# A hybrid convolution and retention network: the order of gate evictions, key transposes and state copies, of weight loads, of last products and last transposes

### What does this kernel compute?

```python
def conv_mixer(h, ...):                 # layers 0 and 2
    a, b, g = split(h @ w_in, 3)        # 1024 -> 3 x 2048
    u = a * sigmoid(b)
    u = depthwise_conv(u, width 31) + dw_b
    u = silu(layer_norm(u))
    return (u * silu(g)) @ w_out        # 2048 -> 1024

def retention_mixer(h, ...):            # layers 1 and 3, 4 heads
    q, k, v, g = split(h @ w_in)        # per head 256, 256, 512, 512
    q, k = rope(q), rope(k)
    # both directions, chunks with decays, state 256 x 512 per direction
    o = scan_forward(q, k, v) + scan_backward(q, k, v)
    return (head_norm(o) * silu(g)) @ w_out, states

x = x + gate * mixer(rms_norm(x) * (1 + scale) + shift)
```

### What does the change do?

Six places. The output product of a convolution layer waits for channel tile 12, 13, 14 and 15 one after the other, where it waited for 15 at its start. In a retention head the key transposes of the first segment step are put ahead of the scores, and ScalarE copies the first two states after the gates and these key tiles. The last transposes of a retention layer and their eviction move into the tail. The load of the last head's output weights is issued after the two late quarters of the head before.

```diff
@@ tail (TensorE)
-            def tail(l, out):
+            def tail(l, out, last_zt=None):
                 for i, (ft, bi) in enumerate(STEPS):
                     out(ft, bi)
                     if i >= 3:
                         rms_sum(l + 1, *STEPS[i - 3])
+                    if i == 4 and last_zt is not None:
+                        last_zt()
@@ conv_o
                 q.wait_ge(cwo_in[ft], l)
+                q.wait_ge(dve_done, ("z", l, 12, bi))
+                for c in range(15):
+                    if c > 12:
+                        q.wait_ge(dve_done, ("z", l, c, bi))
+                    e.matmul(by_phase(po, bi), lhsT=wv[:, c, :], rhs=conv_out(c, bi), start=(c == 0), stop=False)
                 q.wait_ge(dve_done, ("z", l, 15, bi))
-                for c in range(15):
-                    e.matmul(by_phase(po, bi), lhsT=wv[:, c, :], rhs=conv_out(c, bi), start=(c == 0), stop=False)
@@ ret_zt
-                claim(("zt", l, h, r), ring=ALL)
+                claim(("zt", l, h, r), ring=TAIL if (h, r) == (H - 1, 4) else ALL)
@@ ret_layer (TensorE)
+                        for r in SEGK[s]:
+                            ret_kt(l, h, r)
                         ret_sc(l, h, SEGS[s])
                         ret_kv(l, h, 0, s)
                         ret_kv(l, h, 1, SEGB[s])
-                        for r in SEGK[s]:
-                            ret_kt(l, h, r)
...
                 mod_drain(4)
-                ret_zt(l, H - 1, 4)
-                tail(l, lambda ft, bi: ret_out(l, H - 1, ft, bi))
+                tail(l, lambda ft, bi: ret_out(l, H - 1, ft, bi), lambda: ret_zt(l, H - 1, 4))
@@ tail (ScalarE)
-            def tail(l):
+            def tail(l, last_z=None):
                 for i, (kt, bi) in enumerate(STEPS):
                     rms_square(l + 1, kt, bi)
+                    if i == 1 and last_z is not None:
+                        last_z()
@@ ret_layer (ScalarE)
                     ret_ks(l, h, 0)
                     ret_ks(l, h, 3)
-                    ret_state(l, h, 0, 0)
-                    ret_state(l, h, 1, 3)
                     for s in range(NSEG):
                         ret_gate(l, h, 2 * s)
                         ret_gate(l, h, 2 * s + 1)
...
                         for r in SEGK[s]:
                             ret_ks(l, h, r)
+                        if s == 0:
+                            ret_state(l, h, 0, 0)
+                            ret_state(l, h, 1, 3)
...
-                ret_z(l, H - 1, 4, j)
-                tail(l)
+                tail(l, lambda: ret_z(l, H - 1, 4, j))
@@ ret_layer (GpSimd)
                 mod_drain(14)
+                for c in (2, 3):
+                    ret_wo(l, j, 2, c)
+                    mod_drain(2)
                 q.wait_ge(pe_done, ("sc", l, 3, 4))
                 q.wait_ge(dve_done, ("qs", l, 3, 2))
                 e.dma_start(out=WO3...)
-                for c in (2, 3):
-                    ret_wo(l, j, 2, c)
-                    mod_drain(2)
                 mod_drain(6)
```

### What does the profiler show before the change?

How to read it: one execution, slowest core, us unless ns; L and a number is a source line. 1 busy time by engine, 2 the same in 40 slices (tenths; PEclk the granted TensorE clock), 3 DMA queues, 4 the chain that set the end, 5 groups by cost and what they waited for, 6 DMA issues and landing times.

```text
span 1803.7 us, 29134 instructions; the slowest of 8 cores (1784.2 to 1803.7 us)
## 1 busy us (share of the span) xinstructions
PE 1600.9 (89%) x9353; PEld 857.5 (48%) x9496; DVE 1030.1 (57%) x1872; ACT 840.2 (47%) x1603; POOL 156.0 (9%) x249
## 2 busy tenths in 40 slices
PE   1479999997999899898877999989899998989895
PEld 0145665453544445444433656644345554444442
DVE  2264544694356566664565545549726466656486
ACT  1622222675346634446363222257724655454644
POOL 2011110110000000001120111001100000010000
PEclk8789999998999999999888999999899999999998
DMA  9467775566026452645953766437600626365043
GB/s 178 121 99 122 131 118 103 87 106 117 1 35 176 78 133 41 128 103 112 173 82 56 130 119 118 83 74 118 122 20 1 160 67 145 74 119 127 36 118 117
DMA packets 134019, 182.44 MB, mean 101 GB/s; under 512 B 15472, under 2 KB 62576, under 8 KB 133360
## 3 DMA queue, kind: packets, MB, share of 16 engines
q0 software_dynamic: 58080, 92.29, 35.1%
q1 hardware_dynamic: 75792, 88.28, 15.4%
HBM read 203.32 MB, written 47.19 MB: 139 GB/s over the span
## 4 chain that ended last, share of the span: by engine, by line
PE 68%; DMA 9%; DVE 8%; ACT 6%; issue 5%; SPq 2%; POOL 0%; DVEq 0%; ACTq 0%; POOLq 0%
PE ps L421 13%; PE ps L506 11%; PE ps L486 8%; PE ps L432 7%; PE ps L497 6%; PE ps L582 5%; DMA ADA<-rwout 3%; PE ps L557 3%; DVE TF L1074 3%; DMA AR<-adaw 2%; DVE AR L1019 2%; PE ps L422 2%; PE ps L583 2%; PE ps L507 2%; PE ps L543 2%
## 5 line engine op out<-in xcount | busy, mean ns | idle before, releaser
L421 PE MATMUL ps<-HT,WA 128*128 128x512 bf16 (+1 forms) x1312 | 275.0, 351 | 37.9 <-ACT HT L679 23.4
L506 PE MATMUL ps<-WB,HT 128*128 128x512 bf16 x1087 | 275.1, 393 | 7.5 <-ACT AR L866 4.4
L1024 DVE SCALAR_TENSOR_TENSOR XT<-ps,MOD,XT 128x512 f32<-128x512 f32 (+1 forms) x240 | 152.3, 658 | 176.8 <-PE ps L583 85.9
L421 PEld LDWEIGHTS ps<-HT,WA 128*128 128x128 bf16 x1344 | 131.9, 100 | 152.2 <-issue 45.7
L979 DVE TENSOR_TENSOR WB<-ps,FST 128x512 bf16<-128x512 f32 (+1 forms) x96 | 57.7, 602 | 215.3 <-ACT FST L695 215.3
L506 PEld LDWEIGHTS ps<-WB,HT 128*128 128x128 bf16 x1120 | 111.2, 101 | 144.3 <-issue 27.2
L432 PE MATMUL ps<-AR 128*128 128x320 bf16 x1024 | 161.7, 302 | 6.6 <-DMA AR<-WB 6.6
L965 DVE TENSOR_TENSOR AR<-ID,ARF 128x1152 bf16<-128x1152 bf16 x128 | 164.8, 1351 | 1.9 <-issue 0.3
L486 PE MATMUL ps<-AR 128*128 128x512 bf16 (+1 forms) x720 | 142.7, 352 | 18.0 <-DVE AR L1019 17.4
L695 ACT ACTIVATE FST<-ps 128x512 f32<-128x512 f32 (+1 forms) x96 | 50.4, 526 | 229.9 <-PE ps L422 229.0
L476 PE MATMUL ps<-HT,WA 128*128 128x512 bf16 (+1 forms) x662 | 136.0, 343 | 3.0 <-ACT TB L760 0.9
(11 more groups left out here) (183 smaller groups left out, 2588.0 us busy)
## 6 DMA issues: line engine op xcount, KB each, us to landing
st<-FST SPq DMA_DIRECT2D x160, 256.0 KB, 3.2
WA<-cwin POOLq DMA_DIRECT2D x32, 512.0 KB, 7.6
WB<-rwvg POOLq DMA_DIRECT2D x16, 1024.0 KB, 12.2
AR<-WB SPq DMA_DIRECT2D x256, 45.0 KB, 4.4
WA<-cwin POOLq DMA_DIRECT2D x32, 256.0 KB, 5.1
AR<-cwout POOLq DMA_DIRECT2D x16, 512.0 KB, 6.0
WA<-rwqk POOLq DMA_DIRECT2D x32, 256.0 KB, 6.2
FST<-ext SPq DMA_DIRECT2D x16, 512.0 KB, 4.5
```

Of the source, the lines that this page charges most:

```text
L421: e.matmul(pa[:, :n], lhsT=WA[sl][:, w_, kt, :], rhs=HT[:, kt, t0:t0 + n], start=(kt == 0), stop=False)
L506: e.matmul(pv[:], lhsT=HT[:, kt, t * 128:(t + 1) * 128], rhs=wv[:, kt, :], start=(kt == 0), stop=False)
L1024: e.scalar_tensor_tensor(out=XT[:, ft, t0:t0 + n], in0=pbank(key)[:, :n], scalar=MODS[l][:, 16 + ft, cond_of(bi):cond_of(bi) + 1], in1=XT[ ...
```

### How long did it take before?

| what | value |
|---|---|
| time, median of 3 | 1800.45 us (1798.85 to 1840.43) |
| profiled execution | 1805.53 us, span of its slowest core 1803.7 us |
| spans of the eight cores | 1784.2 to 1803.7 us |
| PE busy | 1600.9 us (89%) |
| DVE busy | 1030.1 us (57%) |
| ACT busy | 840.2 us (47%) |
| chain that ended last, by engine | PE 68%, DMA 9%, DVE 8%, ACT 6%, issue 5% |

### What happened to the run time?

New time over old: 0.993, so faster.

| | before | after |
|---|---|---|
| time, median | 1800.32 us | 1786.39 us |
| ratio, with its 95% interval | | 0.993 (0.991 to 0.9949) |
| spans of the eight cores, profiled execution | 1784.2 to 1803.7 us | 1771.2 to 1783.2 us |

The kernel became 0.7% faster, about 13 us. 1780 us were forecast; the measured time lies inside the stated range of 1766 to 1796. Each kernel was timed several times with the kernel before beside it, and a ratio compares only the executions in which no half of the chip ran at a lower clock than the other, so it is not exactly the quotient of two medians given here.

The account below looks back on a forecast made before the run. The matrix engine (PE), busy 89% of the span, was taken to bound the kernel. Gains of 14, 6, 7 and 2 us sum to 29 us, less 9 us for late state updates: 1780 us, range 1766 to 1796.

Parts of the forecast that it names:

- Head starts: At eight retention head starts: 14 us gained, 3 us per middle head, 1 us per first head, nothing for last heads.
- Clock: Behind a head-start wait six products took 2.77 us at half clock, seven before it 1.67; part of the 14 us.
- Convolution output: First output tile of both convolution layers: fifteen of sixteen matmuls run inside PE's wait, 3.24 us a layer, 6 us gained.
- Output weights: Two late quarters no longer queue behind the 1 MB tile: the longest wait, 7.7 us, mostly goes, 7 us gained.
- Last transposes: In the last layer a 2.9 us wait goes, 2 us gained after ACT's later squares; layer 1's wait stays.
- The deduction of 9 us for late state updates: State updates on DVE start some 8 us later and hold product banks longer: 9 us taken off the gain.

### Why was the prediction right in the time and wrong in several of its terms?

The main cause of the measured 0.7% (1800.3 to 1786.4 us) is the new order at the starts of the retention heads: ScalarE evicts the gates ahead of its copies of the running state, and TensorE transposes the keys ahead of the scores. With these two changes alone the kernel took 1784.4 us, ratio 0.9905 (0.9876 to 0.9934). The other parts nearly cancel. The load order of the output weights alone gave 0.9966, and the last transposes moved into the tail alone gave 1.0034. The split wait of the convolution's output product was never run alone; in the changed kernel it won nothing that the trace shows.

**Head starts, forecast 14 us, measured 12.7 in the heads it named: right in size.** Four middle heads at 3 us each and 1 us for each first head were forecast, and nothing for the last heads. The four middle heads gave 14.0 us (102.5 to 99.0 us each), and the first heads lost 0.7 us each instead of winning 1. The last heads gave 1.2 and 1.9 us with the head change alone. ScalarE's order is what frees PE: with it alone the middle heads were 99.3 us, and PE's eight waits for the gate eviction fell from 19.9 to 5.3 us. But that kernel gained only half as much (0.9956 for 0.9905), as PE then waited about 11 us for product banks that VectorE's later state updates still held, for about 1 us with both orders changed. With TensorE's order alone the waits for the gate eviction grew to 22.9 us, moved from the key transposes to the state products, and the time was 0.9987 of before (0.9941 to 1.0033). So the two changes are worth most together.

**Clock: forecast as a part of it, and more than half of the gain at a middle head's start.** In the second head of layer 3 the gate products start 2.05 us earlier and then take 3.45 us instead of 6.06, at a granted clock of 1.00 where it was 0.50. PE's waits in that stretch are 0.41, 1.32 and 0.86 us, where they were 0.41, 2.96 and 0.87. That it is the shorter wait which keeps the clock up is an inference: at the start of layer 3's tail a wait of 2.93 us stood ahead of the same output products in two kernels, and the first three of them took 4.3 us on all cores of the kernel before and 2.6 us on six of eight with the head change alone. The matmuls follow each other at 0.216 us in full clock (3.24 us for fifteen) and at 0.43 us in half clock. The Trainium skill, page "TensorE: Matmul & The Clock Gate", section "Wait — 56ns, not 53.3ns?", has the same two distances for 512 columns, 215.7 and 426.7 ns; the trace agrees.

**Convolution output, forecast 6 us: the step that failed.** The prediction said that fifteen of the sixteen matmuls of the first tile would run inside PE's wait. None did; the first output matmul of layer 0 still started 82.0 us after the first gate product, behind a wait of 9.2 us as before. The prediction took the releaser that the wait names, VectorE's product of the last channel tile, for the only one. The first output product also needs a PSUM bank. In layer 0 the bank whose turn it was held the last gate product, which ScalarE evicted 0.36 us before PE started, in the kernel before as in the one after. In layer 2 the data came last before, but the bank was free only 0.69 us ahead of PE's start, and after the change it too was the last gate's. The output products take their banks in turn from a ring of six. With only that ring turned by one bank, the first fourteen matmuls ran 9.1 us earlier after the first gate product (72.9 us for 82.0), and the changed kernel took 1779.0 us, 0.9898 of before (0.9875 to 0.9921), not 0.993. The stretches from the first gate product to the second block's outputs became 4.5 and 3.7 us shorter, so the price of 3.24 us a layer was about right once a bank was free. The Trainium skill, page "Perfetto Trace Analysis", section "Optimization Strategy", says that "the same gap repeating for a stretch of the kernel" on the engine that should be saturated can mean that PSUM or SBUF does not suffice to allocate the next tile. Here the gap came once in each convolution layer, and what the next tile lacked was one bank of the ring; the run that changed only the bank shows it.

**Output weights, forecast 7 us: right.** The two late quarters of a head's output weights landed in 9.5 us instead of 16.3 us once the last head's weights (1 MB) were issued behind them, PE's wait of 7.7 us became 0.8 us, and the last head of layer 1 took 85.9 us instead of 92.0. With the load order alone the quarters landed in 10.0 us, the head took 85.6 us, and the kernel 0.9966 of before (0.9954 to 0.9979). Two smaller waits for such weights in other heads, 4.1 us together on core 2, were forecast to stay; they fell to 0.2 us there in the changed kernel, while core 0 had none even before, so they are not the change's.

**Last transposes, forecast a gain of 2 us: wrong in sign.** Alone this part makes the kernel 0.34% slower (1803.9 us; 1.0034, 1.0021 to 1.0047). The prediction counted the removed wait of 2.9 us and the later squares of the next norm, and not the bank: in layer 3 the first output product now takes the bank of the transposes just issued and waits 4.8 us for their eviction. In both tails the moved eviction stands ahead of the third square, and PE waits 1.5 us for it, which with the moved transposes makes each tail about 2 us longer. The part also turns the ring, so that the convolution of layer 2 meets the bank of the last gate: its output products start 1.06 us later.

**The deduction of 9 us for late state updates: too large.** VectorE's updates start 14.1 us after a middle head's first transpose instead of 7.3, near the delay of 8 us that was forecast, but they hardly stall PE: its waits for them were 0.0 to 2.3 us a core before and are 1.0 to 2.7 us now. The stall that the deduction paid for came only where ScalarE's order was changed alone (9.0 to 15.6 us). About 1 us is given back in a middle head. The four terms came 14 us short (the convolution 0 for 6 us, the transposes about -4 for 2, the weights 6 for 7, the heads 12.7 for 14), and the 9 us deducted were hardly needed beside them; what is left of the two is the 6 us by which 1780 us was too low. That the time lay inside the range owes much to this cancelling, and that part is luck.

What stays open: what decides whether the clock falls behind a wait of about 3 us; and how far the parts act on one another, as the product of the three ratios alone is 0.9905 and that of the changed kernel 0.993, inside the spread of the intervals.

### What carries over to other kernels?

Where tiles take PSUM banks in turn, a wait has two ends, the data and the bank's last holder: before a wait is split or an instruction moved, write down which tile holds the bank that it will get, and when that is evicted. An eviction that frees banks for the matrix engine goes ahead of copies that only feed a slower loop, but look at what those copies then release later. A wait can cost more than its length, since the granted clock may be lower behind it: price it from rows of that place, as the same wait was followed by either clock here. A small load that is needed soon is issued ahead of a big one that is needed late.

### What did the runs show that had not been expected?

- The releaser that a wait names can be a coincidence. In layer 0 the output product's wait is put down to VectorE (9.22 us), which ended a product at the moment when PE started, though not the one that PE needed; the bank had been released 0.36 us before. The distance was 0.36 us in both kernels, which gave it away.
- A change that wins nothing alone can be half of a gain. The key transposes put ahead of the scores gave 0.9987 alone (0.9941 to 1.0033), and the state copies put behind the gates 0.9956, but both together 0.9905.
- Where a slow clock falls matters as much as how long it lasts. With the key transposes alone moved, PE waited more in all (22.9 for 19.9 us) and its gate products began no earlier, yet the middle heads became 0.8 to 2.2 us shorter, since the half clock now lay over four state products.
- One more claim in a ring costs at a distance: the moved transposes of layer 1 made the output products of layer 2's convolution start 1.06 us later (80.9 to 82.0 us after its first gate product), in the changed kernel and with that part alone.
